# Two experts' tokens gathered by one set of 256-column matmuls, the eight fills spread over three weight units

### Which function is being tuned?

```python
logits = xf.astype(jnp.float32) @ router.astype(jnp.float32)
top_v, top_i = lax.top_k(logits, TOP_K)              # 2 of 8
gates = jax.nn.softmax(top_v, axis=-1)
...
xb = xf[tok_buf].reshape(nblk, ROUTE_BLOCK, dm)      # the tokens of an expert
def expert_block(args):
    xblk, e = args
    return (silu(xblk @ w1[e]) * (xblk @ w3[e])) @ w2[e]    # 1024 -> 2816 -> 1024
yb = lax.map(expert_block, (xb, blk_e)).reshape(cap, dm)
return jnp.zeros_like(xf).at[tok_buf].add(yb * gate_buf[:, None])
```

### What was edited?

The loop over experts becomes a loop of four turns with two experts, x = 0 and 1, written out in each. The tokens of both experts are gathered at once: the one-hot matrix of two experts is 256 columns wide, a fill has 4 matmuls, and there are eight fills. In the second expert they stand after unit 29 (fills 0 to 3), after unit 30 (4 and 5, in banks 2 and 3) and after unit 31 (6 and 7, in banks 4 and 1), and unit 32 waits until fills 4 to 7 are read out. `xe_hi` and `xe_lo` hold two experts, `pick` gets a second zeroed expert. Ahead of the loop DVE writes the one-hot matrices of the first two experts in two operations before the first gather.

```diff
+NEXT_FILLS = {NEXT_AT: range(4), NEXT_AT + 1: (4, 5), NEXT_AT + 2: (6, 7)}     # NEXT_AT is unit 29
...
-    for i in range(4):
-        f.add(f"gather {i}", 4 + i)
+    for i in range(8):
+        f.add(f"gather {i}", 4 + i % 4)
...
-        if j == NEXT_AT:
-            for i in range(4):
-                f.add(f"next {i}", (5, 4, 0, 1)[i])
-    per["expert"] = f.repeat(before, NE)
+            for i in NEXT_FILLS.get(j, []) if x else []:
+                f.add(f"next {i}", (5, 4, 0, 1, 2, 3, 4, 1)[i])
+    per["pair"] = f.repeat(before, NE // 2)
...
-            pick = sb("pick", [P, 2, NE + 1, P], f32r)
+            pick = sb("pick", [P, 2, NE + 2, P], f32r)
...
-            xe_hi = sb("xe_hi", [P, KT, P], f32r)
-            xe_lo = sb("xe_lo", [P, KT, P], f32r)
+            xe_hi = sb("xe_hi", [P, 2, KT, P], f32r)
+            xe_lo = sb("xe_lo", [P, 2, KT, P], f32r)
...
# DVE: the one-hot matrices, and the read-out of the odd fills (ACT's of the even ones is alike)
-                TTn(pick[:, :, 0, :], cols("iota").unsqueeze(1).broadcast_to([P, 2, P]),
-                    wide(slot_of[:, :, 0], P, [P, 2, P]), ALU.is_equal).then_inc(pick_ready, 1)
                 for tt in range(2):
-                    last = TTn(pick[:, tt, 1:NE, :], ...
+                    last = TTn(pick[:, tt, 0:2, :], ...
+                last.then_inc(pick_ready, 1)
+                for tt in range(2):
+                    last = TTn(pick[:, tt, 2:NE, :], ...
...
-                nc.vector.tensor_copy(xe_lo[:, 2 * i - 2:2 * i + 2, :], ps[:, :].rearrange("p (k s) -> p k s", k=4)
+                nc.vector.tensor_copy(xe_lo[:, :, i - 1:i + 1, :], ps[:, :].rearrange("p (k x s) -> p x k s", k=2, x=2)
...
-                        if j == NEXT_AT:
-                            for i in (1, 3):
+                        for i in NEXT_FILLS.get(j, []) if x else []:
+                            if i % 2:
                                 gathered(f"next {i}", i)
...
# PE
-            def gather(names, e):
-                for i in range(4):
-                    ...
-                    for j in range(4):
-                        kt = 4 * (i // 2) + j
-                        for tt in range(2):
-                            last = mm(ps[:, j * P:j * P + P], src[:, tt, kt * P:kt * P + P],
-                                      pick[:, tt, ds(e, 1), :]..., start=tt == 0, stop=tt == 1)
+            def gather(name, i, e):
+                src = (utok_hi, utok_lo)[i % 2]
+                pe.wait_ge(*t.free(name))
+                ps = bank_of(name)
+                for j in range(2):
+                    kt = 2 * (i // 2) + j
+                    for tt in range(2):
+                        last = mm(ps[:, 256 * j:256 * j + 256], src[:, tt, kt * P:kt * P + P],
+                                  pick[:, tt, e, :].rearrange("p a s -> p (a s)"), start=tt == 0, stop=tt == 1)
+                last.then_inc(full_of(name), 1)
...
-                            if j == UPE - 1:
-                                for i in (2, 3, 1):
+                            if j == UPE - 1 and x:
+                                for i in (4, 5, 6, 7):
                                     pe.wait_ge(*t.read(f"next {i}"))
...
-                with t.loop(NE, unit_loops("expert", fill_loops("expert")), NE) as e:
+                with t.loop(NE // 2, unit_loops("pair", fill_loops("pair")), NE // 2) as i_pair:
+                    for x in range(2):
+                        expert(x, i_pair * 2 + x)
```

More of the change, by code:

```diff
@@ L292, in plan_fills @@
     before, u = list(f.n), ORDINAL[UNIT_AT["moe"]]
[L293 to L296, removed]
-        if j == UPE - 1:
-            f.add("y 0", 6, u + j)
-            f.add("y 1", 7, u + j)
-        if j == BACK_AT:
-            for i in range(4):
-                f.add(f"back {i}", 4 + i)
-        if j in T_AT:
-            f.add(f"T {T_AT[j]}", 4 + T_AT[j] % 2)
-        if j == NEXT_AT:
-            for i in range(4):
-                f.add(f"next {i}", (5, 4, 0, 1)[i])
-    per["expert"] = f.repeat(before, NE)
+    for x in range(2):
+        for j, (m, c, h) in enumerate(EXPERT_UNITS):
+            last = j + 1 == UPE or EXPERT_UNITS[j + 1][:2] != (m, c)
+            if m != "w2" and last:
+                f.add(f"{m} {x} {c}", 2 * (c % 2) + (m == "w3"), u + UPE * x + j)
+            if j == UPE - 1:
+                f.add(f"y {x} 0", 6, u + UPE * x + j)
+                f.add(f"y {x} 1", 7, u + UPE * x + j)
+            if j == BACK_AT:
+                for i in range(4):
+                    f.add(f"back {x} {i}", 4 + i)
+            if j in T_AT:
+                f.add(f"T {x} {T_AT[j]}", 4 + T_AT[j] % 2)
+            for i in NEXT_FILLS.get(j, []) if x else []:
+                f.add(f"next {i}", (5, 4, 0, 1, 2, 3, 4, 1)[i])
+    per["pair"] = f.repeat(before, NE // 2)
     for i in range(4):
@@ L510, in read @@
                 b, n = FILLS.at[name][:2]
-                return bank_read[b], self.at(bank_read[b], n + later_turns * FILLS_PER["expert"][b])
+                return bank_read[b], self.at(bank_read[b], n + later_turns * FILLS_PER["pair"][b])
             def free(self, name):
@@ L581, in backbone @@
         outputs = [scan_steps(), [s for s in scan_steps() if s[0] < 2]]
-        UNIT_LOOP = {"expert": UPE, "pass": NE * UPE}
+        UNIT_LOOP = {"pair": 2 * UPE, "pass": NE * UPE}
         def unit_loops(kind, extra=None):
@@ L877, in gathered @@
                 ps = bank_of(name)
-                copy(xe_hi[:, 2 * i:2 * i + 4, :], ps[:, :].rearrange("p (k s) -> p k s", k=4)
+                copy(xe_hi[:, :, i:i + 2, :], ps[:, :].rearrange("p (k x s) -> p x k s", k=2, x=2)
                      ).then_inc(read_of(name), 1)
             with t.loop(passes, {**unit_loops("pass", fill_loops("pass")), y_hi_ready: NE}, 1) as i_pass:
-                for i in (0, 2):
+                for i in range(0, 8, 2):
                     gathered(f"gather {i}", i)
@@ L888, in _, with expert @@
                          ).then_inc(read_of(f"PT {i}"), 1)
-                with t.loop(NE, {**unit_loops("expert", fill_loops("expert")), y_hi_ready: 1}, NE) as e:
+                def expert(x):
                     for j, (m, c, part) in enumerate(EXPERT_UNITS):
-                        split(ahead[0] + j)
+                        split(ahead[0] + UPE * x + j)
                         last = j + 1 == UPE or EXPERT_UNITS[j + 1][:2] != (m, c)
                         if m == "w1" and last:
-                            act.wait_ge(*t.full(f"w1 {c}"))
-                            ps, w = bank_of(f"w1 {c}"), CHUNKS[c]
+                            act.wait_ge(*t.full(f"w1 {x} {c}"))
+                            ps, w = bank_of(f"w1 {x} {c}"), CHUNKS[c]
                             if c >= 2:
-                                act.wait_ge(*t.read(f"w3 {c - 2}"))
+                                act.wait_ge(*t.read(f"w3 {x} {c - 2}"))
                             nc.scalar.activation(sil[:, c % 2, 0:w], ps[:, 0:w], ACT.Silu
-                                                 ).then_inc(read_of(f"w1 {c}"), 1)
+                                                 ).then_inc(read_of(f"w1 {x} {c}"), 1)
                         if j in T_AT:
@@ L902, in _ @@
                             n_t = CHUNKS[c_t] // P
-                            act.wait_ge(*t.full(f"T {c_t}"))
-                            ps = bank_of(f"T {c_t}")
+                            act.wait_ge(*t.full(f"T {x} {c_t}"))
+                            ps = bank_of(f"T {x} {c_t}")
                             copy(hT_hi[:, c_t % 2, 0:n_t, :], ps[:, 0:n_t * P].rearrange("p (k s) -> p k s", k=n_t)
                                  ).then_inc(hT_hi_ready, 1)
-                        if j == NEXT_AT:
-                            for i in (0, 2):
+                        for i in NEXT_FILLS.get(j, []) if x else []:
+                            if i % 2 == 0:
                                 gathered(f"next {i}", i)
@@ L911, in _ @@
                             for half in range(2):
-                                act.wait_ge(*t.full(f"y {half}"))
-                                ps = bank_of(f"y {half}")
+                                act.wait_ge(*t.full(f"y {x} {half}"))
+                                ps = bank_of(f"y {x} {half}")
                                 last_ins = copy(y_hi[:, 512 * half:512 * half + 512], ps[:, :], scale=gcol[:, :])
                             last_ins.then_inc(y_hi_ready, 1)
+                with t.loop(NE // 2, {**unit_loops("pair", fill_loops("pair")), y_hi_ready: 2}, NE // 2):
+                    expert(0)
+                    expert(1)
             t.loops.append((passes - 1, fill_loops("pass")))
@@ L1412, in give_back @@
                     dve.wait_ge(*t.read(f"{which} {i}"))
-            per_expert = {dve_chain: 1, y_hi_ready: 1, hT_hi_ready: len(CHUNKS)}
+            per_pair = {dve_chain: 2, y_hi_ready: 2, hT_hi_ready: 2 * len(CHUNKS)}
```

(108 more changed lines are left out.)

### Where does the old version spend its time?

How to read it: one execution, slowest core, us unless ns; L and a number is a source line. 1 busy time by engine, 2 the same in 40 slices (tenths; PEclk the granted TensorE clock), 3 DMA queues, 4 the chain that set the end, 5 groups by cost and what they waited for, 6 DMA issues and landing times.

```text
span 1770.0 us, 25335 instructions
## 1 busy us (share of the span) xinstructions
PE 1690.0 (95%) x8420; PEld 1399.7 (79%) x8420; DVE 1330.3 (75%) x1832; ACT 955.6 (54%) x1240; POOL 41.0 (2%) x35
## 2 busy tenths in 40 slices
PE   5999998899999999899878999999999999999997
PEld 2676887788888888788777888888888888888886
DVE  6764657586667645567566989899898989899897
ACT  5443236342122222442445777787777777787775
POOL 0000000200000000100120000000000000000000
PEclk7999999999999999899987999999999999999998
DMA  7465211255555454253025989999898989999893
GB/s 291 159 208 191 72 49 48 72 191 190 188 193 179 156 165 143 72 179 106 25 72 198 373 334 361 351 324 376 307 393 300 385 327 359 354 325 376 297 398 121
DMA packets 111230, 407.42 MB, mean 230 GB/s; under 512 B 12352, under 2 KB 12352, under 8 KB 111040
## 3 DMA queue, kind: packets, MB, share of 16 engines
q1 hardware_dynamic: 111168, 406.59, 64.3%
HBM read 405.49 MB, written 1.05 MB: 230 GB/s over the span
## 4 chain that ended last, share of the span: by engine, by line
PE 84%; DVE 7%; issue 4%; ACT 3%; DMA 1%; DVEq 0%; POOL 0%; ACTq 0%; SPq 0%; POOLq 0%
PE bank L1481 25%; PE bank L1483 25%; PE bank L1482 24%; DVE wlo L936 3%; PE bank L1902 2%; PE bank L1539 1%; DVE h L1409 1%; PE bank L1990 1%; PE bank L1561 1%; DMA raw<-stream 1%; ACT whi L655 1%; PE bank L1632 1%; PE bank L1766 1%; PE bank L1510 1%; PE bank L1550 1%
## 5 line engine op out<-in xcount | busy, mean ns | idle before, releaser
L655 ACT ACTIVATE whi<-raw 128x1024 fp32r<-128x1024 f32 x472 | 476.7, 1052 | 367.8 <-PE bank L1483 349.7
L936 DVE TENSOR_TENSOR wlo<-raw,whi 128x1024 fp32r<-128x1024 f32 x472 | 556.7, 1220 | 74.1 <-ACT whi L655 69.1
L1481 PE MATMUL bank<-whi,xe_hi 128*128 128x512 f32 (+1 forms) x768 | 291.9, 380 | 3.6 <-DVE wlo L936 3.6
L936 DVE TENSOR_TENSOR wlo<-raw_more,whi 128x1024 fp32r<-128x1024 f32 x240 | 282.3, 1220 | 15.3 <-ACT whi L655 11.2
L1483 PE MATMUL bank<-whi,xe_lo 128*128 128x512 f32 (+1 forms) x768 | 287.5, 374 | 0.0
L1482 PE MATMUL bank<-wlo,xe_hi 128*128 128x512 f32 (+1 forms) x768 | 287.1, 374 | 0.0
L1481 PE MATMUL bank<-u_hi,whi 128*128 128x512 f32 (+1 forms) x672 | 250.9, 373 | 15.1 <-DVE u_lo L1063 5.8
L655 ACT ACTIVATE whi<-raw_more 128x1024 fp32r<-128x1024 f32 x240 | 242.7, 1054 | 23.0 <-PE bank L1483 21.0
L1482 PE MATMUL bank<-u_lo,whi 128*128 128x512 f32 (+1 forms) x672 | 248.3, 370 | 0.0
L1483 PE MATMUL bank<-u_hi,wlo 128*128 128x512 f32 (+1 forms) x672 | 247.9, 369 | 0.0
L1481 PEld LDWEIGHTS bank<-whi,xe_hi 128*128 128x128 f32 x768 | 144.9, 189 | 31.5 <-DVE wlo L936 6.6
(11 more groups left out here) (240 smaller groups left out, 2048.2 us busy)
## 6 DMA issues: line engine op xcount, KB each, us to landing
raw<-stream SPq DMA_DIRECT2D x528, 512.0 KB, 5.8
raw_more<-stream SPq DMA_DIRECT2D x240, 512.0 KB, 5.9
h<-tokens SPq DMA_DIRECT2D x1, 2048.0 KB, 14.1
out<-result SPq DMA_DIRECT2D x2, 512.0 KB, 2.7
par<-params SPq DMA_DIRECT2D x1, 721.5 KB, 4.1
```

Source lines behind the costliest of these rows:

```text
L655: nc.scalar.activation(whi[slot_of_split(n)][:, c], src, ACT.Copy).then_inc(hi_ready, 1)
L936: TTn(wlo[slot_of_split(n)][:, c], raw_half(n, i)[0], whi[slot_of_split(n)][:, c].bitcast(f32), ALU.subtract).then_inc(lo_ready, 1)
L1481: mm(dst, a_hi, b_hi, start=start, stop=False)
```

### How fast was the old version?

| | before |
|---|---|
| time, median of 3 | 1770.72 us (1769.7 to 1771.51) |
| the profiled execution, time and span | 1771.89 us, 1770.0 us |
| busy: PE, DVE, ACT | 1690.0, 1330.3, 955.6 us |
| chain of waits that ended last, share of PE | 84% |
| HBM traffic over the span | 230 GB/s |

### Did it help?

The edit cost 0.59% of the run time.

The changed kernel takes 1780.34 us (1779.72 to 1781.88, five runs) against 1770.72 us, a ratio of 1.0059 with a 95% interval of 1.0048 to 1.0071: 9.6 us slower. The profiled execution spans 1778.6 us against 1770.0.

What follows compares the result with a forecast made beforehand. The prediction took PE to bound the kernel where the change acts. From 1770.7 us it took 13 for wide gathers, added 1 and 4, took 1.5 for vanished waits: about 1761 us, range 1757 to 1768.

Steps and rivals of the forecast that it cites:

- PE bounds the stage: Between two gathers in the expert loop, PE is busy 71 us of 71, DVE 65.7, so PE sets the time.
- Wide gathers save 3.2 us a pair, 13 us: In the loop, 32 wide matmuls take about 3.8 us for two experts against 7.04: 13 us saved over four pairs.
- The gather ahead of the loop, with as many matmuls and a longer one-hot step, loses perhaps 1 us: Before the loop, the gather keeps 32 matmuls and waits for a slightly longer one-hot step: perhaps 1 us lost.
- PE will stand about 1 us a pair ahead of unit 32, the pair's last unit of weights, for the read-out of the gathers just ahead of it: At unit 32, PE waits for fills 6 and 7: about 1 us in each pair, 4 us in all.
- PE's short wait for split weights at an expert's start may vanish where the loop no longer turns, 1 to 2 us back: At each expert's start, PE's wait for split weights may vanish where the loop no longer turns: 1 to 2 us back.
- The way to the other side: the bunched read-outs of the gathers put DVE's splitting of the weights behind, and PE waits: In the loop, late splitting cancels PE's gain and adds 1 us a pair: 1775 us; slower by over 0.2% given 0.04.

### Why was the prediction wrong?

The main cause of the slowdown is the loop, not the gather. With two experts written out in its body, the loop's code is no longer kept from one turn to the next; at each of the three turns back PE stood for 5.8 to 7.5 us in which it waited for no semaphore and no engine, while packets of code came in on the instruction queues, and then ran at 1.2 GHz for about 3 us more. ACT stood too, for up to 8.5 us, and DVE's first work waited for ACT's. The changed kernel with no loop, all pairs written out and all else equal, took 1750.9 us against 1780.3, so the three turns cost 29.4 us; the wider gathers by themselves gained. In the trace 26.3 us of that are PE's stands and slow matmuls at the turns.

The measured time as a sum from the kernel before, by runs: seven turns back over code that is held removed, -4.5 us (the kernel before written out took 1766.2); the wide gathers with all that goes with them, -15.3 us; three turns back over code that is not held, +29.4 us. Together +9.6 us. Taken in the other order the signs are the same: the loop over pairs with the narrow gathers kept took 1791.9 us, +21.1, and the wide gathers on top of it gave back 11.5.

- *PE bounds the stage.* Right. Between turns it is busy 71 us of 71 before and after the change.
- *Wide gathers save 3.2 us a pair, 13 us.* Right: eight wide fills take 3.84 us in place of 7.04, four times.
- *The gather ahead of the loop, with as many matmuls and a longer one-hot step, loses perhaps 1 us.* Wrong in sign. It and what follows up to the first expert's first matmul took 13.6 us before (939.34 to 952.92) and 9.8 us after (937.30 to 947.13). The gather kept about its length, 6.9 us before and 6.4 after, but the clock returned to full sooner: from 945 to 950 us the granted clock was 0.50 before and 1.00 after, and the following rows of 16 small matmuls each took 3.5 and 3.7 us before and 1.8 and 2.0 after. The first expert's first nine matmuls, most of them still at the lower clock before, gained 1.2 us more, so this term was about 5 us to the good.
- *PE will stand about 1 us a pair ahead of unit 32, the pair's last unit of weights, for the read-out of the gathers just ahead of it.* Right: 0.9 us, four times, for DVE's read-out.
- *PE's short wait for split weights at an expert's start may vanish where the loop no longer turns, 1 to 2 us back.* This is the step that failed. It treated the turn of the loop as a thing that only becomes rarer. The waits for the split weights did go, from 3.6 us to 0.2, but a turn over a body of two experts costs 9.8 us where one over the body of one expert had cost 0.65, and the sum had no term for that.
- *The way to the other side: the bunched read-outs of the gathers put DVE's splitting of the weights behind, and PE waits.* Not what happened. With nothing changed but the loop, gathers as before, the kernel took 1791.9 us; with the bunched gathers and no loop it took 1750.9.

The prediction had to look at one more thing in the profile of before: which queues are silent in the loop. The kernel's instruction queues move 16 KB and 8 KB at a time up to about 1050 us and then nothing until the end, which says that the body of the loop was being kept; it does not say that a body twice as long will be.

These rows of the profile before and after are that sign (queue, kind: packets, MB, share of 16 engines). Before:

```profile
q8 instruction: 40, 0.66, 0.1%
q14 instruction: 22, 0.18, 0.0%
```

After:

```profile
q8 instruction: 77, 1.26, 0.3%
q14 instruction: 55, 0.45, 0.1%
```

The program has half the turns and the same work, and its instruction traffic doubled. The Trainium skill, "Runtime: NRT & Kernel Launch", section "Instruction fetch mechanics", says that a sequencer fetches its code ahead in sequence and that a taken branch to a target outside the window of two pages that it holds stalls until that page has come; it gives 128 KiB for TensorE's instruction memory, 32 KiB for most engines', and blocks of 16 KiB. The trace agrees in this: written-out code ran without a stand, and only turns back stood. It does not agree with a window of two pages for PE, since the loop before turned back seven times over more code than that by the estimate below, at 0.65 us a turn and without an instruction packet.

How much code it was can be estimated from the packets of q8, which are PE's. Between 1160 and 1360 us, nearly one turn of the changed loop, 10 of 16 KB came, so 160 KB for two experts' code and 80 KB for one's. The kernel before written out moved 29 packets more than with its loop (69 against 40) for the code of seven more experts, so 68 KB for one's and 136 KB for two's. The page's 128 KiB for TensorE lies between one expert's code and two experts' by either estimate. No run here places the border more closely.

Not settled: what each of the stand's parts is. PE's stand was 5.8 to 7.5 us over the three turns for a body of two experts and 6.1 us for one of four. In each of the changed kernel's three turns a q8 packet came 2 to 3 us ahead of PE's second matmul (in the first turn between 1149.0 and 1149.5 us, the matmul at 1151.79), but which packet ended the stand was not tried; nor was it tried whether ACT or DVE makes the 13.4 us that pairs on these two alone cost.

### What carries over to other kernels?

Before writing more work into a loop's body, look whether the instruction queues are silent while the loop runs: if they are, the body is being kept, and a longer one can cost several us at each turn back, 9.8 us here. Then either keep the body short, each engine for itself, or write the loop out altogether: straight code was brought in here without any stand, and with no loop the changed kernel was 1.2% faster than the kernel before rather than 0.6% slower, 0.9% of it by the wide gathers. And fp32r matmuls of 128 columns took nearly as long as those of 256 (0.110 us against 0.12), so it pays to fill 256 columns, if the way there leaves the loop's length alone.

### What did the runs show of the hardware?

A turn back of a loop whose code is not kept cost 8.6 to 9.8 us here, with bodies of two or four experts alike; one whose code is kept, 0.65 us. At the lower clock the matmuls of 128 and of 256 columns cost the same, 0.21 us each. The stand also costs clock: after PE had stood for 5.45 us, its matmuls ran 0.43 us apart in place of 0.23 for some 3 us.

PE alone with the long body cost 23.1 us over the kernel before, ACT and DVE alone 13.4 us, all three 21.1 us: the stands of engines that turn back at the same time overlap.

The clock came back sooner in the kernels with wide gathers. In the gather ahead of the loop, 32 matmuls back to back in both kernels and at 1.2 GHz at the start, the clock stayed there until about 955 us with 128 columns and rose at about 943 us with 256. It rose late, about 16 us after the gather's start, in all five kernels with narrow gathers and about 6 us after it in all three with wide ones. That the width does this is not shown apart from what else changed with it, the one-hot step and the number of read-outs. Busy time by stretches, before and then after:

```profile
945.00:950.00 5.00, 5.00 (x25) 5.00 (x25) 0.95 (x3) 0.35 (x1) 0.00 (x0) 0.50 0.48 194
```

```profile
945.00:950.00 5.00, 5.00 (x34) 4.49 (x35) 0.17 (x1) 3.87 (x6) 0.00 (x0) 1.00 0.07 26
```
